# Plain float32 weights in the mixer's output projection and the band feed-forward of a hybrid streaming trunk

### What does this kernel compute?

```python
def swiglu(x, w_gu, w_down):                      # D_MODEL 1024, D_FF 2816
    g, u = jnp.split(x @ w_gu, 2, axis=-1)
    return (jax.nn.silu(g) * u) @ w_down

def rg_lru_block(h, w_in, conv_w, conv_b, gate_w, gate_b, a_param, w_out):
    xb, yb = jnp.split(h @ w_in, 2, axis=-1)
    gate = jax.nn.gelu(yb)
    ...
    _, hseq = lax.associative_scan(combine, (a, u), axis=1)
    return (hseq.astype(h.dtype) * gate) @ w_out

def reference(x, ...):
    h = x
    for layer in range(DEPTH):                    # DEPTH 2
        h = h + 0.5 * swiglu(rmsnorm(h, ffn_norm[layer, 0]), ffn_w_gu[layer, 0], ffn_w_down[layer, 0])
        hn = rmsnorm(h, mix_norm[layer])
        if layer < N_A_LAYERS:
            h = h + rg_lru_block(hn, ...)
        else:
            h = h + swa_sink_attention(hn, k_band, v_band, valid, ...)
        h = h + 0.5 * swiglu(rmsnorm(h, ffn_norm[layer, 1]), ffn_w_gu[layer, 1], ffn_w_down[layer, 1])
        if layer == N_A_LAYERS - 1:
            k_band, v_band, valid = shared_kv(h, kv_norm, w_kv, pos)
    return rmsnorm(h, final_norm)
```

### Which lines change?

The blocks of the mixer's output projection and of the band feed-forward (74 blocks) are multiplied as they landed, in plain float32, one matmul where there were three, and their inputs (`y`, the gained band, the products) stay in plain float32 as well. `round_weights` and `split_weights` end with the last block of the recurrence, and the buffers that held split inputs, split products and the extra slot of the ring become landing places: both halves of each slot of the ring, the prefix's `hg` and `act` buffers and the scanned states.

```diff
-LRU_PLACES = {"lru_first": (0, 1, 4, 5), "lru_second": (2, 6), "lru_third": (3,)}
-RAW_LRU = sum(len(places) for places in LRU_PLACES.values())
+RAW_LRU = 4
...
-EXTRA_SLOTS = {RING: (OUT, XB[DT - 1])}
-
-
-N_SPLIT = FFN[1]
+N_SPLIT = OUT
...
-RAW_PLACES = {"early": (RAW_EARLY, -1, N_BLOCKS), "prefix": (4, LRU0 + 3, N_BLOCKS), "product": (2, LRU0 + 3, N_BLOCKS),
-              "product_once": (2, LRU0 + 3, N_ONCE), "scaled": (2, OUT, N_BLOCKS), "lru_first": (4, OUT + 2, N_BLOCKS),
-              "chunk_once": (1, OUT + 3, FFN[0] + 20), "lru_second": (2, OUT + 3, N_BLOCKS),
-              "lru_third": (1, OUT + 4, N_BLOCKS), "y_hi": (1, FFN[0] - 1, N_BLOCKS), "y_lo": (1, FFN[0] - 1, N_BLOCKS),
-              "x_hi": (1, FFN[0] + GU_BLOCKS - 1, N_BLOCKS), "x_lo": (1, FFN[0] + GU_BLOCKS - 1, N_BLOCKS),
-              "slot0": (2, LAST_IN_SLOT[0], N_BLOCKS), "slot1": (2, LAST_IN_SLOT[1], N_BLOCKS),
-              "slot2": (2, LAST_IN_SLOT[2], N_BLOCKS), "slot3": (2, LAST_IN_SLOT[3], N_BLOCKS),
-              "slot4": (2, LAST_IN_SLOT[4], N_BLOCKS), "band_products": (4, FFN[1] - 1, N_BLOCKS)}
+LAST_IN_SLOT = [max(b for b in range(N_SPLIT) if W_SLOT[b] == n) for n in range(RING)]
+RAW_PLACES = {"early": (RAW_EARLY, -1, N_BLOCKS), "act_upper": (4, LRU0 - 1, N_BLOCKS), "prefix": (4, LRU0 + 1, N_BLOCKS),
+              "hg": (8, XB[DT - 1], N_BLOCKS), "slot0": (2, LAST_IN_SLOT[0], N_BLOCKS),
+              "slot1": (2, LAST_IN_SLOT[1], N_BLOCKS), "slot2": (2, LAST_IN_SLOT[2], N_BLOCKS),
+              "slot3": (2, LAST_IN_SLOT[3], N_BLOCKS), "act_lower": (4, GATE[-1], N_BLOCKS),
+              "scanned": (RAW_LRU, OUT + 2, N_BLOCKS)}
...
-    if b < FFN[0]:
-        return b >= RING and b not in (OUT + 5, OUT + 7)
-    n = place_in_stage(b) + 1
-    return n in (3, 5) or n > 5 and n % 4 == 1
+    return b >= RING
...
-            stream_hi = sb("stream_hi", [P, 2 * D], F32R, where=part)
-            raw_scaled = sb("raw_scaled", [P, 2, BLK], where=part)
-            stream_lo = sb("stream_lo", [P, 2 * D], F32R, where=part)
-            w_extra = sb("w_extra", [P, 2, BLK], F32R, where=part)
-            products_hi = sb("products_hi", [P, 3 * BLK], F32R, where=part)
-            raw_product_hi = sb("raw_product_hi", [P, BLK], where=part)
-            products_lo = sb("products_lo", [P, 3 * BLK], F32R, where=part)
-            raw_product_lo = sb("raw_product_lo", [P, BLK], where=part)
-            raw_late = sb("raw_late", [P, RAW_LRU, BLK], where=part)
+            raw_ring = sb("raw_ring", [P, 2 * RING, BLK], where=part)
+            raw_hg = sb("raw_hg", [P, 8, BLK], where=part)
+            raw_act = sb("raw_act", [P, 8, BLK], where=part)
+            raw_scanned = sb("raw_scanned", [P, RAW_LRU, BLK], where=part)
+            products = sb("products", [P, FT * BAND], where=part)
...
+                elif place == "act_upper":
+
+                    sp.wait_ge(w_used, LRU0)
                 elif place == "prefix":
 
                     sp.wait_ge(hg_split, 2 * DT)
                     sp.wait_ge(band_copied, 1)
-                elif place in ("product", "product_once"):
-
-                    sp.wait_ge(w_used, LRU0)
-                elif place == "scaled":
+                elif place == "hg":
 
                     sp.wait_ge(w_used, XB[DT - 1] + 1)
-                elif place == "chunk_once":
-
-                    sp.wait_ge(conv_done, DT)
-                elif place in ("lru_first", "lru_second", "lru_third"):
-
-                    sp.wait_ge(y_product, ("lru_first", "lru_second", "lru_third").index(place) + 1)
-                elif place in ("y_hi", "y_lo"):
-
-                    sp.wait_ge(w_used, FFN[0])
-                elif place in ("x_hi", "x_lo"):
-
-                    sp.wait_ge(w_used, FFN[0] + GU_BLOCKS)
                 elif place.startswith("slot"):
 
                     sp.wait_ge(w_used, LAST_IN_SLOT[int(place[-1])] + 1)
-                elif place == "band_products":
-
-                    sp.wait_ge(w_used, FFN[1])
+                elif place == "act_lower":
+
+                    sp.wait_ge(w_used, GATE[-1] + 1)
+                elif place == "scanned":
+
+                    sp.wait_ge(y_product, (1, 1, 2, 3)[PLACE[b][1]])
...
-            def head_of_y(piece):
-                tiles = Y_PIECES[piece]
-                act.wait_ge(y_product, piece + 1)
-                nc.scalar.activation(y_hi[:, tiles, :], y_f32[:, tiles, :], ACT.Copy).then_inc(y_rounded, 1)
...
-            def stream_heads(p, half):
-
-                if GAINS[p][1] != BAND:
-                    return
-                tiles = slice(4 * half, 4 * half + 4)
-                act.wait_ge(h_gained, 2 * p + half + 1)
-                nc.scalar.activation(band_slot(stream_hi, FFN_SLOT)[:, tiles, :], gained[:, 0, tiles, :],
-                                     ACT.Copy).then_inc(x_rounded, 1)
...
-            def rest_of_y(piece):
-                tiles = Y_PIECES[piece]
-                dve.wait_ge(y_rounded, piece + 1)
-                nc.vector.tensor_tensor(y_lo[:, tiles, :], y_f32[:, tiles, :], y_hi[:, tiles, :].bitcast(F32),
-                                        ALU.subtract).then_inc(y_split, 1)
...
-            for b in range(LRU0, OUT):
-                split_weights(b)
...
+            def whole_block(b, n_k, k0, k_tiles, x, banks, cols, ready):
+
+                wait_loaded(b)
+                groups = len(banks)
+                for k in range(k0, k0 + n_k):
+                    if ready is not None:
+                        ready(k)
+                    for n, dst in enumerate(banks):
+                        at = ((k - k0) * groups + n) * cols
+                        mm = nc.tensor.matmul(dst[:, 0:cols], x[:, k, :], raw(b)[:, at:at + cols], start=(k == 0),
+                                              stop=(k == k_tiles - 1))
+                mm.then_inc(w_used, 1)
...
-                        band_block(first + i, 2, k, blocks, x_hi, x_lo, bank[4 + half:5 + half], HALF, ready)
+                        whole_block(first + i, 2, k, blocks, x, bank[4 + half:5 + half], HALF, ready)
...
-                            band_block(b, per_block, i * per_block, DT, x_hi, x_lo, bank[2 * (c % 2):2 * (c % 2) + 2],
-                                       cols, ready)
+                            whole_block(b, per_block, i * per_block, DT, band_x, bank[2 * (c % 2):2 * (c % 2) + 2], cols,
+                                        ready)
...
-            project(0, y_hi, y_lo, lambda k: pe.wait_ge(y_split, (0, 0, 0, 0, 1, 1, 2, 2)[k] + 1))
+            project(0, y_f32, lambda k: pe.wait_ge(y_product, (0, 0, 0, 0, 1, 1, 2, 2)[k] + 1))
```

More of the change, by code:

```diff
@@ L94 @@
 TURN_BEHIND = 4
-ROUNDED_EARLY = 2
 HALF_B_BEHIND = (0, 1, 0)
@@ L102 @@
 LRU_CONST_STEPS = 26
-EXTRA_SLOTS = {RING: (OUT, XB[DT - 1])}
-N_SPLIT = FFN[1]
+N_SPLIT = OUT
 def weight_slots():
-    last = {n: n - RING for n in range(RING)} | {n: before for n, (_, before) in EXTRA_SLOTS.items()}
+    last = {n: n - RING for n in range(RING)}
     slots, behind = [], []
     for b in range(N_SPLIT):
-        free = [n for n in last if n < RING or EXTRA_SLOTS[n][0] <= b]
-        slots.append(min(free, key=last.get))
+        slots.append(min(last, key=last.get))
         behind.append(max(last[slots[-1]], behind[-1] if b else -RING))
@@ L127 @@
 W_SLOT, SPLIT_BEHIND = weight_slots()
-N_ONCE = FFN[0] + sum(CHUNK_BLOCKS[:4])
-LAST_IN_SLOT = [max(b for b in range(N_SPLIT) if W_SLOT[b] == n) for n in range(RING + 1)]
-RAW_PLACES = {"early": (RAW_EARLY, -1, N_BLOCKS), "prefix": (4, LRU0 + 3, N_BLOCKS), "product": (2, LRU0 + 3, N_BLOCKS),
-              "product_once": (2, LRU0 + 3, N_ONCE), "scaled": (2, OUT, N_BLOCKS), "lru_first": (4, OUT + 2, N_BLOCKS),
-              "chunk_once": (1, OUT + 3, FFN[0] + 20), "lru_second": (2, OUT + 3, N_BLOCKS),
-              "lru_third": (1, OUT + 4, N_BLOCKS), "y_hi": (1, FFN[0] - 1, N_BLOCKS), "y_lo": (1, FFN[0] - 1, N_BLOCKS),
-              "x_hi": (1, FFN[0] + GU_BLOCKS - 1, N_BLOCKS), "x_lo": (1, FFN[0] + GU_BLOCKS - 1, N_BLOCKS),
-              "slot0": (2, LAST_IN_SLOT[0], N_BLOCKS), "slot1": (2, LAST_IN_SLOT[1], N_BLOCKS),
-              "slot2": (2, LAST_IN_SLOT[2], N_BLOCKS), "slot3": (2, LAST_IN_SLOT[3], N_BLOCKS),
-              "slot4": (2, LAST_IN_SLOT[4], N_BLOCKS), "band_products": (4, FFN[1] - 1, N_BLOCKS)}
+LAST_IN_SLOT = [max(b for b in range(N_SPLIT) if W_SLOT[b] == n) for n in range(RING)]
[4 more added lines that the diff above has]
+              "scanned": (RAW_LRU, OUT + 2, N_BLOCKS)}
 def raw_places():
@@ L263, in trunk_program @@
         with ExitStack() as part:
[L264 to L269, removed]
+            sb("before_early", [P, 2 * RING * BLK + 4 * DT * S], where=part)
             early_hi = sb("early_hi", [P, EARLY, BLK], F32R, where=part)
@@ L274, in trunk_program @@
         with ExitStack() as part:
-            sb("before_stream", [P, 2 * RING * BLK], where=part)
```

(125 more changed lines are left out.)

### What did one profiled run look like?

One profiled execution on the slowest core, in us unless ns is written; L12 is line 12 of the kernel. 1 busy time (PEld: TensorE's weight loads), 2 busy tenths in 40 slices (PEclk: granted clock), 3 DMA queues, 4 the chain that ended last, 5 costly groups with the idle time before them and its releaser, 6 DMA issues.

```text
span 836.6 us, 8422 instructions; the slowest of 8 cores (829.8 to 836.6 us)
## 1 busy us (share of the span) xinstructions
PE 748.7 (89%) x3294; PEld 528.6 (63%) x3294; DVE 405.7 (48%) x452; ACT 294.8 (35%) x385; POOL 279.5 (33%) x123
## 2 busy tenths in 40 slices
PE   4999999999999999997988577899999978997775
PEld 2778788888888888885876465688763412631211
DVE  3763213333212444579678998899962112221001
ACT  4642223333212333334274565678720001310001
POOL 0164454444444764446611543444420000000000
PEclk9999999999999999998999887999999999999998
DMA  8823332323331242322921457989999999999994
GB/s 244 301 87 114 121 122 87 99 101 101 101 97 54 85 143 101 101 100 74 311 93 51 151 178 250 303 249 333 341 318 343 313 341 315 343 311 342 325 335 149
DMA packets 47606, 165.77 MB, mean 198 GB/s; under 512 B 6224, under 2 KB 6352, under 8 KB 47568
## 3 DMA queue, kind: packets, MB, share of 16 engines
q1 hardware_dynamic: 46320, 163.99, 59.9%
q10 hardware_dynamic: 1248, 1.25, 0.6%
HBM read 164.96 MB, written 0.26 MB: 197 GB/s over the span
## 4 chain that ended last, share of the span: by engine, by line
PE 59%; DVE 17%; DMA 15%; issue 3%; ACT 3%; SPq 1%; POOL 0%; DVEq 0%; ACTq 0%
PE bank L1410 14%; PE bank L1412 14%; PE bank L1411 14%; PE bank L1500 6%; DMA raw_early<-weights_dram 6%; DVE w_lo L479 5%; DMA raw_ring<-weights_dram 5%; DMA raw_late<-weights_dram 2%; DVE lru_x L1052 2%; DMA raw_products_lo<-weights_dram 2%; PE bank L1512 2%; DVE w_extra L479 2%; PE bank L1484 1%; PE bank L1485 1%; PE bank L1486 1%
## 5 line engine op out<-in xcount | busy, mean ns | idle before, releaser
L479 POOL TENSOR_TENSOR w_lo<-raw_early,w_hi 128x1024 fp32r<-128x1024 f32 (+1 forms) x83 | 207.5, 2508 | 234.0 <-ACT w_hi L598 233.9
L1410 PE MATMUL bank<-hg_hi,w_hi 128*128 128x512 f32 x384 | 152.3, 397 | 17.6 <-DVE w_lo L479 12.8
L598 ACT ACTIVATE w_hi<-raw_early 128x1024 fp32r<-128x1024 f32 (+1 forms) x102 | 105.3, 1039 | 163.4 <-PE bank L1412 144.2
L1412 PE MATMUL bank<-hg_hi,w_lo 128*128 128x512 f32 x384 | 151.1, 393 | 0.0
L1411 PE MATMUL bank<-hg_lo,w_hi 128*128 128x512 f32 x384 | 150.9, 393 | 0.0
L1410 PEld LDWEIGHTS bank<-hg_hi,w_hi 128*128 128x128 f32 x384 | 73.1, 190 | 34.7 <-issue 14.1
L942 DVE TENSOR_TENSOR tmp<-bank,rstd 128x512 f32<-128x512 f32 x44 | 30.1, 691 | 114.8 <-PE bank L1412 114.8
L1411 PEld LDWEIGHTS bank<-hg_lo,w_hi 128*128 128x128 f32 x384 | 73.2, 191 | 15.5 <-issue 0.2
L1412 PEld LDWEIGHTS bank<-hg_hi,w_lo 128*128 128x128 f32 x384 | 72.9, 190 | 15.4
L1410 PE MATMUL bank<-act_hi,w_hi 128*128 128x512 f32 x176 | 68.6, 390 | 0.5 <-DVE act_lo L1002 0.5
L1411 PE MATMUL bank<-act_lo,w_hi 128*128 128x512 f32 x176 | 68.5, 389 | 0.0
(11 more groups left out here) (295 smaller groups left out, 1209.4 us busy)
## 6 DMA issues: line engine op xcount, KB each, us to landing
raw_early<-weights_dram SPq DMA_DIRECT2D x136, 512.0 KB, 7.5
raw_late<-weights_dram SPq DMA_DIRECT2D x42, 512.0 KB, 15.7
h<-weights_dram SPq DMA_DIRECT2D x28, 512.0 KB, 9.7
raw_ring<-weights_dram SPq DMA_DIRECT2D x24, 512.0 KB, 19.2
raw_scaled<-weights_dram SPq DMA_DIRECT2D x12, 512.0 KB, 13.9
raw_stream_hi<-weights_dram SPq DMA_DIRECT2D x10, 512.0 KB, 18.2
raw_stream_lo<-weights_dram SPq DMA_DIRECT2D x10, 512.0 KB, 18.9
raw_products_lo<-weights_dram SPq DMA_DIRECT2D x9, 512.0 KB, 19.1
```

Of the source, the lines that this page charges most:

```text
L479: unit.tensor_tensor(lo[:, cols], raw(b)[:, cols], hi[:, cols].bitcast(F32), ALU.subtract).then_inc(done, 1)
L598: nc.scalar.activation(weight_slot(n)[0][:, cols], raw(n)[:, cols], ACT.Copy).then_inc(w_rounded, 1)
L1410: nc.tensor.matmul(dst, hi, x_hi[:, k, :], start=(k == 0), stop=False)
L1412: mm = nc.tensor.matmul(dst, lo, x_hi[:, k, :], start=False, stop=(k == k_tiles - 1))
```

### How long did it take before?

| what | value |
|---|---|
| time, median of 3 runs | 836.42 us (834.89 to 837.19) |
| the profiled execution's own time | 838.82 us |
| its span on the slowest core (5) | 836.6 us (cores: 829.8 to 836.6) |
| PE busy | 748.7 us (89%) |
| DVE busy | 405.7 us (48%) |
| ACT busy | 294.8 us (35%) |
| POOL busy | 279.5 us (33%) |
| HBM read | 164.96 MB, 197 GB/s over the span |

### Did it help?

New time over old: 0.969, so faster.

The changed kernel takes 809.84 us (809.48 to 810.27) where the kernel before takes 835.79 us on the same chip: a ratio of 0.969 (95% interval 0.9678 to 0.9702). The profiled execution spans 802.2 to 807.4 us by core. The forecast was 821 us with a range of 806 to 838 us.

What follows compares the result with a forecast made beforehand. TensorE bounds the band feed-forward, ending near 631 us, and, with the weight stream run ahead, also what follows: 631 + (218 - 30) = 819 us, plus 2 us of waits, gives 821 us, range 806 to 838 us.

Steps and rivals of the forecast that it cites:

- plain float32 costs TensorE more: Mixer's output projection to end of band feed-forward: 1.73 us a block with plain matmuls, against 1.4 us with split ones.
- the band feed-forward would end 12 us later: End of the band feed-forward: near 631 us instead of 618.5 us, from dearer blocks less an earlier start.
- Its start: Band feed-forward's start: 9 us earlier than about 519 us, as the split of y and the input's split go.
- The 66 blocks of the band feed-forward: Blocks behind about 519 us before the change: some 121 us with their transposes in place of 99.5.
- what follows would be bound by TensorE: Behind the band feed-forward: 218 us less 30 us idle, from 631 to 819 us, plus 2 us of waits.
- the stream done well before, near 804 us: Last stages: 41 landing places filled, 109 blocks left at 631 us, so the weight stream ends near 804 us.
- The forecast's strongest rival: Landing places come free in an order holding the stream back; 12 us come on top, 848 us; no separate chance given.

### Why the kernel became faster, and where the forecast was off

**The main cause.** The kernel's last 200 us are set by the weight stream, and the changed kernel lets that stream run ahead earlier and further. From 450 to 620 us it moves 51.6 MB where it moved 42.4; the 9.2 MB more are 28 us at 329 GB/s. The last block that TensorE waits for landed at 795.9 us where it landed at 825.0 us, and the end came 11.5 us behind it, as before (11.6 us): the span fell by 29.2 us. With the plain matmuls kept but 21 landing places in place of 41, the kernel was 0.7% slower than the kernel before instead of 3.1% faster (841.6 against 809.8 us, both scaled by what the kernel before took on the same chip): that is the whole gain. The buffers can be landing places only because the splits' heads and rests no longer lie in them; that link is of the program's making.

**That plain float32 costs TensorE more was right.** The forecast had 1.73 us a block in place of 1.4, from the full-width float32 matmuls that the kernel before already had. The changed kernel's chain shows 9 blocks in 15.45 us, 1.72 us each. In the Trainium skill, "FP8 and Floating Point Precision", section "TensorE Precision Notes", true float32 is four passes through the array. The trace agrees roughly: 0.87 us for a plain matmul of 512 columns is 3.8 times the 0.23 us of one of the three split ones.

**That the band feed-forward would end 12 us later was wrong: it was 2 us.** The forecast had it end at 631 us, and it ended at 620.4. Two terms were mis-sized. (1) Its start was put at 510 us and came at 503.8. The forecast took off the waiting for the split of y and for the input's split, but not that GpSimd's weight splits slow VectorE in the recurrence, nor that TensorE's clock would no longer fall while it waits. With five such subtractions put back, and nobody waiting for them, the last product of y came 7 us later and the output projection ended 8 us later; with the split of y alone put back it ended 3 us later. In the kernel before, core 4 ran the last blocks of the output projection at a granted clock of 0.50 to 0.55 (500 to 510 us) with 0.43 us a matmul, where 0.23 us is usual; in the changed kernel the clock stood at 1.00 there. How much of the gain in the start is the clock's alone, no run separates. (2) The 66 blocks of the band feed-forward were put at 121 us with their transposes and took 116.6. As a block cost what was forecast, the excess lies in what was added for the transposes: some 7 us, against 3 us in the chain.

**That what follows would be bound by TensorE was right in its length and not in its mechanism.** The forecast gave 188 us of TensorE's time plus 2 us of waits from the end of the band feed-forward to the end of the kernel, with the stream done well before, near 804 us. It took 187 us. But from 769 us on TensorE went at the pace of the landings, its waits for blocks were 6.5 us, and its last blocks came right behind the last landing. Its own work was less than 188 us: PE was busy for 172.0 us, against 181.0 in the same stretch before. The forecast took that work from the kernel before by subtracting idle time, but a TensorE that waits for each block is also busy for longer: 1.08 us for a block's four records instead of some 0.86 us within an unbroken run. With 56 waits before and 17 after, this alone is an estimated 9 us. Waits too low and work too high nearly cancelled, which is luck. On the slowest core the span came to 807.4 us, 13.6 us under the 821: 6.2 us from the start, 4.4 us from the 66 blocks and 3.0 us from here.

The same luck stands in a run with TensorE delayed so that the band feed-forward ended at 629.3 us, near the forecast's 631. It took 820.3 us when scaled by the kernel before, the forecast's time, but with the last landing at 812.5 us and 12.5 us of waits for blocks.

**Why the dearer matmul is free, and a late one is not.** With each matmul cut to 424 of 512 columns the band feed-forward ended 22 us earlier and the time stayed at a ratio of 0.9687 (0.969 uncut): the stream was busy all the time and TensorE waited earlier and longer, from 660 us on. With the band feed-forward begun some 12 us late the kernel lost 10.5 us. The changed kernel stands where the two limits meet: between 570 and 620 us its cores moved 302 to 324 GB/s, against 332 to 334 later, so the landing places just fill, and less work of TensorE buys next to nothing while more is paid almost in full. The run with fewer columns did not gain even the 2 to 4 us that this dip holds. Its stream was slower: 324 to 328 GB/s at the full share, where the changed kernel had 332 to 334, an estimated 6 us over the last 300 us. So this run excludes a gain of 20 us, and does not measure one of a few us; why its stream was slower is open.

**The forecast's strongest rival** was that landing places come free in an order that holds the stream back. It did not decide with 41 places. With 21 the stream was held back, and the time was then 841.6 us on the first chip's scale, near the 848 us named for it.

### What carries over to other kernels?

Where a later stage is bound by the weight stream, buffer space in the stage before it is time: here one 512 KB place free in time was worth 1.6 us (32 us for twenty), the landing time of its block, though TensorE's work for that block became 23% dearer. Before costing a change of arithmetic, add up the bytes moved by the time the stream becomes the limit, before and after. Do not take an engine's own work, in a stage where it waits for data, as the stage less its idle time: here that was an estimated 9 us too much. Then test both directions, since at the point where two limits meet a saving is worth next to nothing and an equal loss counts almost in full (10.5 us for some 12).

### What did the runs show of the hardware?

GpSimd's subtractions of 128x1024 float32 (2.2 to 2.8 us each) slow VectorE while they run, though the two share no data: SCALAR_TENSOR_TENSOR with both inputs in SBUF goes from 0.77 to 1.8 us, the mean of three (up to 2.9 us in the kernel before), while the TENSOR_TENSOR that reads one input from PSUM kept its 0.68 us in the same stretch. The Trainium skill, "SBUF — State Buffer", section "Who interferes with whom", says that VectorE instructions with two SBUF inputs contend with GpSimd instructions that read SBUF, and that those with one outside the two-port modes do not; these rows agree. What was not foreseen is its size at a distance: 8 us of a kernel's critical path from five instructions that nobody waits for, 1.4 us of them behind the wait, where TensorE ran at a lower granted clock (0.75).

The busy share of the DMA engines does not tell the rate. With the landing places full they stood at 0.99 with 289 GB/s (570 to 600 us of the run with the late start), and at 1.01 with 337 GB/s in the same stretch of the kernel before.
